# The conv branch's LayerNorm: a square root and a reciprocal in place of a bit trick with Newton steps

**Profile.** The page is one execution under the profiler, slowest core; times in us unless marked ns, Lnnn a source line. Parts: engine busy times, 40 slices in busy tenths (PEclk is TensorE's granted clock), DMA queues, the critical chain, the costliest instruction groups (busy, mean ns, idle before and its releaser), DMA issues.

```text
span 2210.6 us, 42499 instructions; the slowest of 8 cores (2200.9 to 2210.6 us)
## 1 busy us (share of the span) xinstructions
PE 2098.7 (95%) x14052; PEld 965.5 (44%) x14052; DVE 1510.6 (68%) x2371; ACT 1017.1 (46%) x1871; POOL 910.7 (41%) x1271
## 2 busy tenths in 40 slices
PE   6599999999889999999999999999989999999994
PEld 2244444444444444444444444444444444444442
DVE  2476666786667666778666677766675667787666
ACT  1344445554445444445534455544453444555442
POOL 1235444553523454445334334434440443444344
PEclk9799999999999999999999999999999999999997
DMA  9865465455636655655988443544236344435431
GB/s 150 176 155 128 120 136 136 124 134 140 126 80 155 155 114 127 139 126 143 191 168 184 117 123 106 131 117 132 77 112 122 99 116 120 121 110 136 117 95 62
DMA packets 209447, 283.07 MB, mean 128 GB/s; under 512 B 94224, under 2 KB 162192, under 8 KB 205392
## 3 DMA queue, kind: packets, MB, share of 16 engines
q1 hardware_dynamic: 191920, 229.24, 40.1%
q0 software_dynamic: 17312, 51.12, 14.2%
HBM read 140.20 MB, written 85.54 MB: 102 GB/s over the span
## 4 chain that ended last, share of the span: by engine, by line
PE 88%; SPq 4%; DMA 3%; DVE 2%; issue 1%; POOL 1%; ACT 0%; DVEq 0%; POOLq 0%; ACTq 0%
PE pb L329 47%; PE pb L420 18%; PE pb L362 11%; PE pb L341 10%; SPq L991 3%; DMA w_gb<-wb 1%; DMA Sb<-a2T 1%; PE pb L404 1%; SPq L981 1%; PE pb L371 1%; DVE xres L646 0%; DVE yT L640 0%; DVE xres L660 0%; POOL yT L892 0%; POOL psc L852 0%
## 5 line engine op out<-in xcount | busy, mean ns | idle before, releaser
L420 PE MATMUL pb<-w_o,yT 128*128 128x512 bf16 x2080 | 461.5, 383 | 15.8 <-POOL yT L892 11.8
L660 DVE SCALAR_TENSOR_TENSOR xres<-xres,pb 128x512 f32<-128x512 f32 (+1 forms) x260 | 173.2, 684 | 354.1 <-PE pb L420 354.1
L476 ACT ACTIVATE nt_a<-xres 128x512 bf16<-128x512 f32 (+1 forms) x260 | 162.7, 626 | 366.2 <-DVE xres L660 365.9
L420 PEld LDWEIGHTS pb<-w_o,yT 128*128 128x128 bf16 x2080 | 205.2, 99 | 266.1 <-issue 26.1
L885 POOL TENSOR_TENSOR tT<-tT,tmpa 128x512 f32<-128x512 f32 x128 | 182.0, 1450 | 321.8 <-ACT tmpa L559 321.7
L850 POOL TENSOR_TENSOR psc<-pst 128x2 f32<-128x2 f32 x130 | 85.3, 657 | 537.7 <-ACT nt_a L476 537.5
L362 PE MATMUL pb<-Sb,Wst 128*32 128x512 bf16 (+1 forms) x4352 | 239.2, 379 | 36.4 <-DMA Sb<-a2T 36.4
L329 PE MATMUL pb<-xT,w_bg 128*128 128x512 bf16 (+1 forms) x1088 | 234.5, 375 | 19.7 <-DMA w_bg<-wb 19.7
L497 ACT ACTIVATE sgb<-pb 128x512 f32<-128x512 f32 x128 | 76.4, 597 | 362.6 <-PE pb L329 362.6
L329 PE MATMUL pb<-xT,w_bv 128*128 128x512 bf16 (+1 forms) x1088 | 230.8, 370 | 8.8 <-DVE csq L770 7.6
L329 PE MATMUL pb<-xT,w_ga 128*128 128x512 bf16 (+1 forms) x1088 | 228.8, 368 | 3.6 <-ACT vn L537 3.6
(11 more groups left out here) (102 smaller groups left out, 2573.1 us busy)
## 6 DMA issues: line engine op xcount, KB each, us to landing
Sb<-a2T SPq DMA_DIRECT2D x512, 135.0 KB, 3.8
xres<-xp SPq DMA_DIRECT2D x64, 512.0 KB, 7.9
x1f<-xres SPq DMA_DIRECT2D x64, 512.0 KB, 2.8
xres<-x1f SPq DMA_DIRECT2D x64, 512.0 KB, 6.4
yp<-xres SPq DMA_DIRECT2D x64, 512.0 KB, 2.7
x1b<-xres POOLq DMA_DIRECT2D x64, 256.0 KB, 4.8
xT<-xpT POOLq DMA_DIRECT2D x15, 1024.0 KB, 10.1
w_o<-wb POOLq DMA_DIRECT2D x4, 1024.0 KB, 22.1
```

The source lines that it names most:

```text
L420: ins = e.matmul(bank(key)[:un.pt, :], lhsT=yT[:, k, 128 * j:128 * j + un.pt], rhs=W["o0" if n2 == 0 else "o1"][:, k, :], start=(k == 0), ...
L476: e.activation(out=junk[:PT, n2, :], in_=xres[j][:PT, 512 * n2:512 * n2 + 512], func=AF.Square, accum_out=pst[:PT, j, 1, n2:n2 + 1]).then_ ...
L660: e.scalar_tensor_tensor(out=xres[j][:PT, 512 * n2:512 * n2 + 512], in0=xres[j][:PT, 512 * n2:512 * n2 + 512], scalar=ALPHA, in1=bank(key) ...
```

**Timings so far.**

| what | before |
|---|---|
| time, median of 3 runs | 2213.77 us |
| profiled execution: its time, span of its slowest core | 2212.16 us, 2210.6 us |
| granted TensorE clock, mean by core | 0.978 to 0.980 |
| busy share of the span: PE, DVE, ACT, POOL | 95%, 68%, 46%, 41% |
| ACT table loads, all | 69 x 1283 ns |
| the nine reciprocal-deviation steps (DVE), 34 units | 177.8 us busy |
| share of the chain that ended last: PE, SPq, DMA, DVE, ACT | 88%, 4%, 3%, 2%, 0% |

**Task.**

```python
def layer_norm(x, g, b):
    xf = x.astype(jnp.float32)
    mu = jnp.mean(xf, axis=-1, keepdims=True)
    var = jnp.mean(jnp.square(xf - mu), axis=-1, keepdims=True)
    y = (xf - mu) * lax.rsqrt(var + LN_EPS)
    return (y * g.astype(jnp.float32) + b.astype(jnp.float32)).astype(x.dtype)
...
    h = jnp.einsum('bsd,de->bse', x, w_in)
    u, v, ga, bv, bg, gb = jnp.split(...)
    u = jax.nn.gelu(u, approximate=False)
    v = layer_norm(jax.nn.gelu(v, approximate=False), a_ln_g, a_ln_b)
    y_a = u * spatial_gating(v, a_ws, a_bias) * jax.nn.silu(ga)
    a = bv * jax.nn.sigmoid(bg)
    c, new_hist = depthwise_causal_conv(conv_hist, a, b_conv_w, b_conv_b)
    y_b = jax.nn.silu(layer_norm(c, b_ln_g, b_ln_b)) * jax.nn.silu(gb)
    y = jnp.einsum('bse,ed->bsd', jnp.concatenate([y_a, y_b], axis=-1), w_out)
    x_new = layer_norm(ALPHA * x + y, post_ln_g, post_ln_b)
```

**Modification.** The variance (`dve_var`) stays as it was. The nine instructions behind it go. ScalarE takes the square root of the variance tile right after the mean (`act_std`), and VectorE takes the reciprocal of that in place (`dve_recip`). In a full unit the small `dve_vshift`, which the normalised v of ScalarE waits for, stood behind the nine steps; it now stands between the variance and the reciprocal.

```diff
+        def act_std(e, un):
+            n, T = un.n, un.T
+            e.wait_ge(s_ev["D"], pb.empty((n, "sq", 0)))
+            e.activation(out=rstd_b[:, 0:T], in_=nt_a[:, 0:T], func=AF.Sqrt).then_inc(s_std, 1)
...
             if un.sample:
...
                 act_mean(e, un)
+                act_std(e, un)
                 act_cs(e, un)
                 return
             if n:
...
                 act_v(e, un)
                 act_mean(e, un)
+                act_std(e, un)
                 act_u(e, un)
                 act_vn(e, un)
                 act_ga(e, un)
...
-        def dve_rstd(e, un):
+        def dve_var(e, un):
             n, T = un.n, un.T
             key = (n, "sq", 0)
             e.wait_ge(s_ev["A"], pb.empty((n, "mean", 0)))
             e.wait_ge(s_grp, pb.full(key))
             e.scalar_tensor_tensor(out=nt_a[:, 0:T], in0=bank(key)[:, 0:T], scalar=LN_EPS, in1=nt_a[:, 0:T],
                                    op0=ALU.add, op1=ALU.subtract).then_inc(s_ev["D"], 1)
-            x, y = nt_a[:, 0:T], rstd_b[:, 0:T]
-            ta, xh = tmpd[0][:, 0:T], tmpd[2][:, 0:T]
-            r0 = 9 * n
-            e.wait_ge(s_ev["D"], pb.empty(key))
-            e.tensor_scalar(out=y.bitcast(I32), in0=x.bitcast(I32), scalar1=1, scalar2=None,
-                            op0=ALU.arith_shift_right).then_inc(s_rs, 1)
-            e.wait_ge(s_rs, r0 + 1)
-            e.tensor_scalar(out=y.bitcast(I32), in0=y.bitcast(I32), scalar1=-1, scalar2=0x5f3759df, op0=ALU.mult,
-                            op1=ALU.add).then_inc(s_rs, 1)
-            e.tensor_scalar(out=xh, in0=x, scalar1=-0.5, scalar2=None, op0=ALU.mult).then_inc(s_rs, 1)
-            for it in range(2):
-                e.wait_ge(s_rs, r0 + 3 * it + 3)
-                e.tensor_tensor(out=ta, in0=y, in1=y, op=ALU.mult).then_inc(s_rs, 1)
-                e.wait_ge(s_rs, r0 + 3 * it + 4)
-                e.tensor_tensor(out=ta, in0=ta, in1=xh, op=ALU.mult).then_inc(s_rs, 1)
-                e.wait_ge(s_rs, r0 + 3 * it + 5)
-                e.scalar_tensor_tensor(out=y, in0=ta, scalar=1.5, in1=y, op0=ALU.add, op1=ALU.mult).then_inc(s_rs, 1)
+
+        def dve_recip(e, un):
+            e.wait_ge(s_std, un.n + 1)
+            e.reciprocal(out=rstd_b[:, 0:un.T], in_=rstd_b[:, 0:un.T]).then_inc(s_rs, 1)
...
         def dve_cnorm(e, un):
-            e.wait_ge(s_rs, 9 * n + 9)
+            e.wait_ge(s_rs, n + 1)
...
                 if n:
                     dve_out(e, units[n - 1], un)
                     dve_vbn(e, un)
-                    dve_rstd(e, un)
+                    dve_var(e, un)
                     dve_vshift(e, un)
...
+                dve_recip(e, un)
                 dve_cnorm(e, un)
                 dve_sgu(e, un)
```

More of the change, by code:

```diff
@@ L217, in build_nc @@
         s_vfd = sem("vfd")
+        s_std = sem("std")
         s_rs = sem("rs")
```

**Estimate beforehand.** TensorE was taken to bound the kernel; its spatial gating comes at 1099.86 in either case, so the unit's terms gave no gain and no loss: no change, 2213 us, 8 times in 10 between 2206 and 2222.

**Outcome.** Change in run time: -0.32%.

The change made the kernel 0.3% faster, which is within 2%: 2209.38 us as the median of 7 runs, against 2213.77 us before; the ratio is 0.9968, 95% interval 0.9954 to 0.9983, which of 2213.77 us is 7.1 us, between 3.8 and 10.2.

The account below looks back on a forecast made before the run.

Parts of the forecast that it names:

- The main cause: Whole kernel: TensorE's chain ends last for nearly the whole span, so the change gives no gain and no loss.
- The terms of the unit: Full unit: variance ends 1088.71, u evictions near 1094.3, normalised v near 1097.2, TensorE's spatial gating at 1099.86 either way.
- Two further loads of 1.28 us: ScalarE, each unit: a square root between two Gelus should need two more table loads, 1.28 us each.
- the root was ready: ScalarE after the variance at 1088.71: one 1.28 us load and about 0.6 us, root ready at about 1090.6.
- the normalised v ended: ScalarE, full unit: ends near 1097.2 instead of 1098.00, 2.7 us in hand before the spatial gating.
- The reciprocal's cost: VectorE after the root: may take 4.3 us before the normalisation starts later than it did; one plain pass 0.69 us.
- The step that failed: VectorE's normalisation: if early, nothing follows, because the gating evictions at 1100.60 wait for TensorE's products anyway.
- only two of TensorE's waits: Over all 34 units: 36.4 us for the conv rows' transfer, 3.6 us for ScalarE's normalised v before a projection.
- The strongest way to slower: Late variance or many-pass reciprocal: gating matmuls wait 2 us in 32 full units, 64 us, 2278 us; over 2% slower 0.03.

**Why the prediction was right, and where its steps were off.**

The prediction said no change, 2213 us, between 2206 and 2222; the kernel took 2209.38 us, and the ratio to before was 0.9968 (0.9954 to 0.9983). By that ratio it is near 2206.7 us, at the lower edge of the range: the range held narrowly, because a gain of about 7 us was put at nothing.

The main cause, that TensorE paces the units and the whole change lies in the slack of ScalarE and VectorE, was right. A full unit took 63.93 us before and after, in 25 of 32, and TensorE was busy 2098.7 us in both, while VectorE lost 41 us and ScalarE gained 97. (The reciprocals take 69 us less than the nine steps; 25 us of that came back because the multiplications of the normalisation, caught by GpSimd's products, took 0.90 us on average instead of 0.70.) With the two table loads of a unit taken away the full unit still took 63.93 us. With the reciprocal taken three times, 6.7 us more on VectorE, it took 65.6 to 67.8 us: the slack exists, and it ends within those 6.7 us.

The terms of the unit were right in size. Two further loads of 1.28 us came as forecast; the root was ready 2.0 us behind the variance (forecast 1.9); the normalised v ended 3.3 us ahead of the gating matmuls (forecast 2.7). Nothing was lost beside the loads: the root ended at 1088.44, the next load started at 1088.46 and the first Gelu stood directly behind it. The Trainium skill's page "ScalarE: Activation LUTs", section "What ACT_TABLE_LOAD costs", gives 1283 ns for the load, which these rows show, and about 1380 ns of draining for each switch besides, which they do not show: 0.02 us lie between the root and the load, and 0.02 us between the load and the Gelu.

The reciprocal's cost was left open: 4.3 us would break even, and one plain pass is 0.69 us. It took 3.35 us, so the normalisation of full units could start a little earlier than behind the nine steps, though it was one instruction against nine.

The step that failed is that an early normalisation gains nothing, because the gating evictions wait for TensorE's products anyway. That holds in units in which TensorE has the next unit's projections to do, and not in the four stretches where it waits for this very work: behind unit 0, around the two units of running frames, and at the end. There it was 0.72, 0.91, 0.60 and 1.40 us, 3.63 in all on core 1. The prediction had read only two of TensorE's waits, 36.4 us for the conv rows' transfer and 3.6 us for ScalarE, and left out those in which the gain came: 11.8 us for GpSimd's products at the end, 7.6 us for the gating evictions and 4.0 us for VectorE's products. (The 3.6 us, too, are not for the normalised v: `L537` is the Gelu of u, which in the units of running frames writes into the tile `vn`.) The output projections behind the shorter waits ran faster too, one of core 1 at a mean granted clock of 0.91 instead of 0.83. With them core 1 gained 4.6 us, and cores 0, 2 and 3 gained 6.2 to 7.0; the ratio stands for 7.1 us (3.8 to 10.2). What the clock gives there is not settled, since behind one and the same wait of 0.86 us this projection took 13.97 us on one core and 15.40 us on another.

Behind unit 0, the shorter VectorE chain is the cause: the change does not move that unit's shift, its chain from the variance to the deviation fell from 6.18 to 5.46 us, and the stretch by the same 0.72 us. In the other three both halves are needed. The earlier shift lets ScalarE's v and gates come earlier, so GpSimd's products start earlier; but they then run beside VectorE's normalisation, whose operations, at the end of the kernel, take 1.57 to 1.75 us instead of 0.69 while the two run together. With the nine steps kept and only the shift moved, three of them were caught so at the end, and the stretches were 12.62, 13.34 and 12.32 us (before 12.51, 12.67, 12.85). With the shorter chain and the shift late they were 12.15, 12.64 and 12.18 us, with both 11.60, 12.07 and 11.45 us, one such operation being caught at the end. So neither the earlier shift alone nor the shorter chain alone gives the gain. Around the units of running frames TensorE waits for VectorE's own four products, which run beside four of GpSimd's: they took 6.40 and 6.25 us before, 5.83 and 6.49 with the shift late, and 4.85 and 5.30 with both, where GpSimd's began 2.2 and 1.7 us ahead of them instead of 0.5 and 0.6.

Over the whole kernel, 1 of the 256 such operations on 512 frames took over 1 us before, 29 after, 65 with only the shift moved, and none with the shift late; the gating evictions, one of whose inputs lies in PSUM, took 0.73 to 0.75 us in all four kernels, though nearly all of them ran beside GpSimd's products. That the stretched operations wait for GpSimd's access to SBUF was not tried by itself. The Trainium skill's page "SBUF — State Buffer", section "SBUF: two separate sides", says that VectorE's instructions with two SBUF inputs and GpSimd's instructions that read SBUF block each other on a shared pair of ports; the rows, 0.69 against 1.57 to 1.75 us, agree with it.

The strongest way to slower, 2 us in each of 32 units, needed a late variance or a reciprocal much slower than it was. About that size came when it was taken three times, 65.6 to 67.8 us a unit, but by another path: TensorE waited not at the gating matmuls but at the next unit's second projection, for a PSUM bank that the late gating evictions had not yet emptied (81.9 us in 31 waits).

**What to carry to other kernels.**

When one engine paces the steady units, read a change's worth from the places where that engine waits: the first and last unit, the odd ones between. Nine cheap steps, and two table loads, a root and a slow reciprocal in their place, came out even in the steady units, because both fitted in the slack; taking one long operation three times is a cheap way to learn how much slack there is, and which wait ends it. Moving an off-path step earlier can collide it with another engine, so two small changes may be worth more or less together than each alone.

**What the runs showed of the hardware that was not expected.**

- A reciprocal of 128x512 f32 on VectorE took 3.35 us, 4.9 times the 0.69 us of a plain two-operand pass of that size; one of 128x64 took 0.55 us.
- A two-operand f32 pass of 128x512 on VectorE, both operands in SBUF, took 1.25 to 1.76 us instead of 0.69 us where it was caught by GpSimd's two-operand f32 pass (29 times after, 65 with only the shift moved); a pass of that size with one operand in PSUM took 0.73 to 0.75 us beside it.
- Two switches of ScalarE's table, 2 x 1.28 us in every unit, 87 us of ScalarE's time in all, cost no full unit anything, and about 3 us in the four stretches where TensorE waits.
